# The modulation's last twenty chunks move from TensorE ahead of the first norm to VectorE dots inside the first merge

**Profiler page.** One profiled execution on the slowest core, in us unless ns is written; L12 is line 12 of the kernel. 1 busy time (PEld: TensorE's weight loads), 2 busy tenths in 40 slices (PEclk: granted clock), 3 DMA queues, 4 the chain that ended last, 5 costly groups with the idle time before them and its releaser, 6 DMA issues.

```text
span 5324.5 us, 41915 instructions
## 1 busy us (share of the span) xinstructions
PE 4551.0 (85%) x12488; PEld 2149.7 (40%) x12488; DVE 3200.5 (60%) x7837; ACT 1236.4 (23%) x3236; POOL 1425.7 (27%) x1284
## 2 busy tenths in 40 slices
PE   9999999987888878888888779989987887888876
PEld 1466655543333333333333225664433333333332
DVE  3334610137777777777777862461137777777776
ACT  0034510002222222222222221351002222222221
POOL 0000000003444444444444430000004444444443
PEclk9999999998999999999999999989999999999999
DMA  8311011018999999999999992002119999999998
GB/s 345 143 56 55 8 67 47 35 37 356 415 420 420 418 415 413 419 407 422 407 416 422 413 372 104 33 31 86 71 44 420 421 419 415 416 414 415 412 419 358
DMA packets 216649, 1517.84 MB, mean 285 GB/s; under 512 B 25520, under 2 KB 26160, under 8 KB 44432
## 3 DMA queue, kind: packets, MB, share of 16 engines
q0 software_dynamic: 184320, 1342.26, 61.0%
q1 hardware_dynamic: 32048, 173.36, 8.7%
q10 hardware_dynamic: 96, 0.10, 0.0%
HBM read 1510.27 MB, written 5.34 MB: 285 GB/s over the span
## 4 chain that ended last, share of the span: by engine, by line
PE 47%; DMA 30%; DVE 16%; ACT 4%; issue 3%; POOL 0%; SPq 0%; DVEq 0%; ACTq 0%; POOLq 0%
DMA arena<-in_peer_uv,expert_u 30%; PE PS L718 13%; PE PS L657 8%; DVE arena L1219 7%; PE PS L662 4%; PE PS L529 4%; PE PS L594 3%; PE PS L476 3%; PE PS L676 2%; PE PS L546 2%; PE PS L571 2%; PE PS L690 1%; PE PS L603 1%; PE PS L637 1%; ACT arena L918 1%
## 5 line engine op out<-in xcount | busy, mean ns | idle before, releaser
L718 PE MATMUL PS<-arena 128*128 128x512 f32 x5120 | 2425.1, 620 | 628.2 <-ACT arena L918 626.7
L1266 POOL DMA_INDIRECT arena<-in_peer_uv,expert_u x1280 | 1425.5, 1114 | 3868.6 <-DVE expert_u L1175 2036.8
L1219 DVE CUSTOM_DVE_ANT_0 arena<-arena,H 128x1024 f32<-128x1024 f32 x1280 | 1545.2, 1224 | 431.8 <-DMA arena<-in_peer_uv,expert_u 419.6
L718 PEld LDWEIGHTS PS<-arena 128*128 128x128 f32 x5120 | 958.5, 196 | 2017.6 <-issue 1149.2
L913 ACT ACTIVATE arena<-arena 128x2 f32<-128x2 f32 x640 | 130.2, 203 | 2129.5 <-DVE arena L1219 2129.4
L918 ACT ACTIVATE arena<-ident,arena 128x128 f32<-128x128 f32 x1280 | 443.9, 394 | 147.2 <-DVE arena L1222 145.8
L690 PE MATMUL PS<-arena 128*128 128x512 f32 (+1 forms) x768 | 310.1, 521 | 1.4 <-ACT arena L759 1.4
L1121 DVE TENSOR_TENSOR arena<-arena,PS 128x768 f32<-128x768 f32 (+1 forms) x32 | 26.3, 822 | 371.9 <-PE PS L662 371.9
L1222 DVE TENSOR_TENSOR arena<-arena 128x2 f32<-128x2 f32 x640 | 104.0, 162 | 232.6 <-ACT arena L913 232.6
L690 PEld LDWEIGHTS PS<-arena 128*128 128x128 f32 x768 | 145.6, 190 | 177.7 <-issue 175.1
L657 PE MATMUL PS<-arena,H 128*128 128x512 f32 (+1 forms) x576 | 212.2, 525 | 1.9 <-ACT arena L863 1.9
(11 more groups left out here) (131 smaller groups left out, 3776.8 us busy)
## 6 DMA issues: line engine op xcount, KB each, us to landing
arena<-in_ada SPq DMA_DIRECT2D x24, 2048.0 KB
arena<-in_peer_uv,expert_u POOLq DMA_INDIRECT x1280, 13.0
H<-in_wgb SPq DMA_DIRECT2D x8, 2304.0 KB, 8.5
arena<-in_wgb SPq DMA_DIRECT2D x8, 2304.0 KB, 8.6
arena<-in_wqs SPq DMA_DIRECT2D x32, 576.0 KB, 8.3
modb<-mods_d SPq DMA_DIRECT2D x32, 256.0 KB, 7.5
arena<-in_w_tok SPq DMA_DIRECT2D x4, 2048.0 KB, 11.4
arena<-in_wqk SPq DMA_DIRECT2D x8, 1024.0 KB, 4.9
```

Source lines behind the costliest of these rows:

```text
L718: mm = pe.matmul(PS[:, 2 * e + half, :], diag[:, c % DIAGS, :], UV[:, c % RING, D + half * 512:D + (half + 1) * 512], start=x == 0, stop=x ...
L1219: dve.tensor_tensor_reduce(row, row, H[:, k, :], 1.0, 0.0, ALU.mult, ALU.add, act_in[:, e, s:s + 1]).then_inc(u_dot, 1)
L1266: pool.indirect_dma_start(UV[:, c % RING, :], None, t["peer_uv"][l], bass.IndirectOffsetOnAxis(ap=expert_u[:, n % AHEAD, s:s + 1], axis=0) ...
```

**Timings so far.**

| | us |
|---|---|
| median of 3 runs | 5336.0 (5330.0 to 5341.9) |
| profiled execution, its own time | 5326.32 |
| its span in the profile | 5324.5 |
| TensorE busy | 4551.0 (85%) |
| VectorE busy | 3200.5 (60%) |
| ScalarE busy | 1236.4 (23%) |
| GpSimd busy | 1425.7 (27%) |

**Computes.**

```python
for l in range(DEPTH):                       # DEPTH = 2
    mod_l = jax.nn.silu(c) @ ada_w[l] + ada_b[l]          # 1024 -> 6*1024
    mod_c = jax.nn.silu(c_ctx) @ ada_w[l] + ada_b[l]
    sh1, sc1, gt1, sh2, sc2, gt2 = jnp.split(mod_l[:, None, :], 6, axis=-1)
    ...
    h = modulate(rms_norm(x, norm1_g[l]), sh1, sc1)       # norm * (1 + sc) + sh
    ...
    x = x + gt1 * merge_branches(z, ya, yb, yc, w_out[l]) # three sigmoid gates, then @ w_out
    ...
    h2 = modulate(rms_norm(x, norm2_g[l]), sh2, sc2)
    x = x + gt2 * peer_ffn(h2, ...)                       # top 16 experts, rows gathered
```

**Patch.** TensorE computes chunks 0 to 3, which hold the shift and scale of the first norm. The other twenty (80 blocks of 128 outputs) come as transposed weights, one block of 128 outputs x 1024 inputs per transfer, issued by GpSimd into the four buffers of `modb`. VectorE multiplies each block with the row silu(c), held on all partitions in `gt`, and sums along it into one column of `res`; blocks below `BOTH` get a second dot with silu(c_ctx). The dots stand between the steps of the first layer's merge. Then the columns get bias and gain, TensorE transposes them once, ScalarE copies and stores them to `mods_d`, and the out projection follows. `n_lat` is 80 and `n_ctx` is 48. The loop of the merge is unrolled on VectorE. Shifts, scales and gates are loaded whole rows at a time and for the context only where used; the gates of the first part and the second norm's rows are requested after the merge, in both layers. The token weights of the first layer are requested ahead of the first norm's rows.

```diff
+MT = MODS // P
+FIRST, BOTH = 2 * KB, MT + 2 * KB
...
-        ada = [view(4096 * r, KB, 512) for r in range(AR)]
-        mrow = view(4096 * AR, AR, 3 * 512)
-        mout = view((4096 + 1536) * AR, AR, 512)
+        Hf = H[:].rearrange("p a b -> p (a b)")
+        ada = [view(0, KB, 512), view(4096, KB, 512), Hf[:, 0:4096].rearrange("p (k n) -> p k n", n=512), view(20736, KB, 512)]
+        mrow = modb[:].rearrange("p a b -> p (a b)")[:, 0:6 * 512].rearrange("p (a b) -> p a b", b=512)
+        mout = view(8192, AR, 512)
+        c_sig = Hf[:, 4096:6144]
+        junk = view(25088, D)
+        junk_row = Hf[:, 5120:6144]
+        n_lat, n_ctx = 2 * MT - FIRST, BOTH - FIRST
+        res = Hf[:, 4608:4608 + P]
+        res_row = Hf[:, 4736:4736 + P]
+        res_fix = Hf[:, 4864:4864 + n_lat + 3 * KB]
...
+        def streams(i, part):
+
+            return 2 if i < (2 if part == 2 else 3) else 1
+
+        gt_count = [sum(16 * streams(m, 2) for m in range(i + 1)) for i in range(2 * DEPTH)]
...
             sp.dma_start(csil[:], t["cc"]).then_inc(s_cc, 16)
-            for r in range(AR):
+            lat_x = t["x"][0].rearrange("(t p) d -> p t d", p=P)
+            ctx_x = t["ctx"][0].rearrange("(t p) d -> p t d", p=P)
+            for r in range(2):
                 sp.dma_start(ada[r], t["ada"][r]).then_inc(s_ada[r], 16)
-                sp.dma_start(mrow[0:2, r, :], t["mrow"][r]).then_inc(s_ada[r], 16)
+            sp.dma_start(mrow[0:2], t["mrow"]).then_inc(s_mrow, 16)
+            for v in range(2):
+                sp.dma_start(gt[:, v, :], t["cr"][v:v + 1, :].to_broadcast([P, D])).then_inc(s_cr, 16)
+            for r in range(2, AR):
+                sp.dma_start(ada[r], t["ada"][r]).then_inc(s_ada[r], 16)
+            sp.dma_start(X[:, 0:LT, :], lat_x).then_inc(s_x, 16)
+            sp.dma_start(X[:, LT:NT, :], ctx_x).then_inc(s_x, 16)
...
-            with sp.Fori(0, DEPTH * MCH // AR - 1) as i:
-                for r in range(AR):
-                    sp.wait_ge(s_mod, AR * i + (AR + r + 1))
-                    sp.dma_start(ada[r], t["ada"][AR * i + r + AR]).then_inc(s_ada[r], 16)
-                    sp.dma_start(mrow[0:2, r, :], t["mrow"][AR * i + r + AR]).then_inc(s_ada[r], 16)
...
+                for part in parts:
+                    for v in range(streams(2 * l + which, part)):
+                        dst = gt[:, v, :] if part == 2 else modb[:, 2 * v + part, :]
+                        o = l * MODS + (3 * which + part) * D
+                        sp.dma_start(dst, t["mods_d"][v:v + 1, o:o + D].to_broadcast([P, D])).then_inc(signal, 16)
...
+                if l == 0:
+                    sp.wait_ge(s_mst[0], 16 * AR)
+                    shifts_scales(0)
+                    sp.wait_ge(n_ss, 1)
                 sp.dma_start(wqk_first, t["wqk"][l * PAIRS]).then_inc(s_wqk, 16)
-                gate_rows(2 * l)
...
+                    sp.wait_ge(s_mst[1], 32)
+                gate_rows(2 * l)
+                shifts_scales(2 * l + 1)
...
-            with pe.Fori(0, DEPTH * MCH // AR) as i:
-                for r in range(AR):
-                    pe.wait_ge(s_ada[r], 32 * i + 32)
-                    pe.wait_ge(s_mod, AR * i + (r + 1))
-                    for k in range(KB):
-                        mm = pe.matmul(PS[0:2, r, :], csil[:, k, :], ada[r][:, k, :], start=k == 0, stop=k == KB - 1)
-                    mm.then_inc(s_mz, 1)
+            for r in range(AR):
+                pe.wait_ge(s_ada[r], 16)
+                for k in range(KB):
+                    mm = pe.matmul(PS[0:2, r, :], csil[:, k, :], ada[r][:, k, :], start=k == 0, stop=k == KB - 1)
+                mm.then_inc(s_mz, 1)
+            pe.wait_ge(s_mod, AR)
...
+                pe.wait_ge(m_m, 2 + 3 * KB)
+                pe.wait_ge(t_col, 1)
+                pe.transpose(PS[:, 7, 0:P], res, ident[:]).then_inc(t_tr, 1)
...
+            act.wait_ge(s_cr, 32)
+            act.activation(c_sig, gt[:].rearrange("p v d -> p (v d)"), ACT.Sigmoid).then_inc(s_csig, 1)
+            for r in range(AR):
+                act.wait_ge(s_mod, r + 1)
+                act.dma_start(t["mods_d"][:, r * 512:(r + 1) * 512], mout[0:2, r, :]).then_inc(s_mst[0], 16)
...
+                act.wait_ge(t_tr, 1)
+                act.activation(res_row, PS[:, 7, 0:P], ACT.Copy).then_inc(t_row, 1)
+                act.wait_ge(t_row, 1)
+                for v, (at, n) in enumerate(((0, n_lat), (n_lat, n_ctx))):
+                    act.dma_start(t["mods_d"][v:v + 1, FIRST * P:(FIRST + n) * P].rearrange("o (j c) -> (o j) c", c=P),
+                                  res_row[at:at + n]).then_inc(s_mst[1], 16)
...
+            dve.wait_ge(s_csig, 1)
+            c_row = gt[:].rearrange("p v d -> p (v d)")
+            dve.tensor_tensor(c_row, c_row, c_sig, ALU.mult).then_inc(s_crow, 1)
+            dve.wait_ge(s_mrow, 16)
+            for r in range(AR):
+                dve.wait_ge(s_mz, r + 1)
+                row = mout[0:2, r, :]
+                if r < 2:
+                    dve.tensor_tensor(row, PS[0:2, r, :], mrow[0:2, r, :], ALU.add).then_inc(s_mod, 1)
+                else:
+                    step.done(dve.tensor_tensor(row, PS[0:2, r, :], mrow[0:2, r, :], ALU.add))
+                    dve.scalar_tensor_tensor(row, row, 1.0, mrow[0:2, r + 2, :], ALU.add, ALU.mult).then_inc(s_mod, 1)
             dve.wait_ge(s_x, 32)
             for k in range(NT):
-                square(k)
-            modulation(chunks // 2, chunks - chunks // 2)
+                square(k, junk)
+            dve.wait_ge(s_const, 16 * 6)
...
             def merge(l):
                 n = live_tiles(l) * P
                 base = 3 * KB * l
-                with step.loop(KB // 2, 4) as i:
-                    for r in range(2):
-                        for b in range(3):
-                            e = 3 * r + b
-                            gate_b, y = sig[:, e % 2, 0:n], PSF[:, 2048 * (e % 2) + 1024:2048 * (e % 2) + 1024 + n]
-                            row = mT[:, 2 * i + r, 0:n]
-                            dve.wait_ge(m_sig, 6 * i + (base + e + 1))
-                            dve.wait_ge(m_y, 6 * i + (base + e + 1))
-                            if b == 0:
-                                dve.tensor_tensor(row, gate_b, y, ALU.mult).then_inc(m_m, 1)
-                            else:
-                                dve.wait_ge(m_m, 6 * i + (base + e + 2))
-                                step.done(dve.tensor_tensor(mtmp[:, 0:n], gate_b, y, ALU.mult))
-                                dve.tensor_tensor(row, row, mtmp[:, 0:n], ALU.add).then_inc(m_m, 1)
+                if l == 0:
+                    dve.wait_ge(s_crow, 1)
+                for e in range(3 * KB):
+                    b = e % 3
+                    gate_b, y = sig[:, e % 2, 0:n], PSF[:, 2048 * (e % 2) + 1024:2048 * (e % 2) + 1024 + n]
+                    row = mT[:, e // 3, 0:n]
+                    dve.wait_ge(m_sig, base + e + 1)
+                    dve.wait_ge(m_y, base + e + 1)
+                    if b == 0:
+                        dve.tensor_tensor(row, gate_b, y, ALU.mult).then_inc(m_m, 1)
+                    else:
+                        dve.wait_ge(m_m, base + e + 2)
+                        step.done(dve.tensor_tensor(mtmp[:, 0:n], gate_b, y, ALU.mult))
+                        dve.tensor_tensor(row, row, mtmp[:, 0:n], ALU.add).then_inc(m_m, 1)
+                    if l == 0:
+                        for j in range(n_lat * e // (3 * KB), n_lat * (e + 1) // (3 * KB)):
+                            mod_dots(FIRST + j)
+                if l == 0:
+                    mod_columns()
...
+            def mod_columns():
+
+                dve.wait_ge(t_fix, 16)
+                for at, n in ((0, n_lat), (n_lat, n_ctx)):
+                    cols = res[:, at:at + n]
+                    step.done(dve.tensor_tensor(cols, cols, res_fix[:, 0:n], ALU.add))
+                    for m, scale in enumerate((4 * KB, MT + KB, MT + 4 * KB)):
+                        if scale - FIRST < n:
+                            one = cols[:, scale - FIRST:scale - FIRST + KB]
+                            step.done(dve.scalar_tensor_tensor(one, one, 1.0, res_fix[:, n_lat + KB * m:n_lat + KB * (m + 1)],
+                                                               ALU.add, ALU.mult))
+                dve.sem_inc(t_col, 1)
+
+            def mod_dots(j):
+
+                block = modb[:, j % AR, :]
+                dve.wait_ge(t_blk[j % AR], 16 * ((j - FIRST) // AR + 1))
+                if j < BOTH:
+                    o = n_lat + j - FIRST
+                    step.done(dve.tensor_tensor_reduce(junk_row, block, gt[:, 1, :], 1.0, 0.0, ALU.mult, ALU.add, res[:, o:o + 1]))
+                o = j - FIRST
+                step.done(dve.tensor_tensor_reduce(block, block, gt[:, 0, :], 1.0, 0.0, ALU.mult, ALU.add, res[:, o:o + 1]), held=t_dot)
...
+            pool.wait_ge(n_h, NT)
+            for r in range(AR):
```

(83 more changed lines are left out.)

**Predicted.** TensorE was taken to bound both the start, by its modulation matmuls, and the first merge. From 5336 us, 125 us gained at the start and 8 us exposed gave 5219 us, stated as 5218 us, range 5203 to 5240.

**Effect.** The edit saved 2.3% of the run time.

| | before | after |
|---|---|---|
| median, us | 5335.96 (5330.0 to 5341.9, 4 runs) | 5212.6 (5209.81 to 5215.44, 4 runs) |
| ratio | 1 | 0.9769 (95% interval 0.9752 to 0.9786) |
| profiled execution: own time, span | 5326.32, 5324.5 | 5211.28, 5209.5 |
| TensorE busy | 4551.0 | 4422.2 |
| VectorE busy | 3200.5 | 3314.9 |

The change makes the kernel 123.4 us faster by the medians. The two profiled executions differ by 115.0 us, because that of before was quicker than every timed one.

What follows compares the result with a forecast made beforehand.

Steps and rivals of the forecast that it cites:

- The start: Ahead of the first norm: with four of 24 chunks left, the norm starts at 50 to 63 us, likely 57, about 125 us earlier.
- What the rows wait for: Before the first norm: four row loads queue behind inputs and the layer's token weights, about 18 MB, 20 MB with the rows.
- The dots: In the first merge: 128 dots, 157 us of VectorE, stay hidden; a step takes 10.1 us, below TensorE's 15.47 us.
- The exposed end: Before the out projection: the last three or four dots, column fixes and transpose stand exposed, about 8 us.
- The rival, blocks that arrive late: In the merge: late blocks hold the next product, all 157 us are exposed, about 5375 us; chance of slower 0.04.
- The sum: Whole kernel: 5336 - 125 + 8 = 5219 us, stated as 5218 us.
- its two terms: The start's gain of about 125 us and the exposed end's cost of about 8 us.

**Why the prediction was right in its sum, and off in some of its steps.**

The main cause of the measured outcome: ahead of the first norm the kernel no longer spends twenty chunks of modulation on TensorE, and VectorE's replacement hides in the merge. The kernel before with those twenty chunks left out, its shifts, scales and gates read from the other four, and nothing of the change in it, ran at 0.977 of its time, the changed kernel at 0.9769; both start their first token matmul at 72.4 us instead of 199.4 us.

- **The start, forecast 125 us.** The first norm was to start at 57 us instead of 182.68 us; it started at 54.96 us, 127.7 us earlier. The four chunks' last sum ended at 40.7 us, near where the fourth chunk's matmuls ended before, as they must. The forecast took the time of the norm from bytes alone, 20 MB in 50 to 63 us, which is 320 to 400 GB/s. The transfers ran at 411 GB/s on average from 10 to 54.9 us, so the rate was put a little too low; the old start's 320 GB/s were held down by TensorE.
- **What the rows wait for.** I said that the row loads queue behind the layer's token weights. By bytes alone those 5.2 MB would be worth 12.8 us at 411 GB/s. With the rows requested first, the norm started at 50.56 us, only 4.4 us earlier, for the four chunks on TensorE end near 39 us whatever is requested. And 3.0 us of it is the small store ahead of the rows (4.22 to 1.20 us) and only 1.0 us the rows (8.60 to 7.62 us); in the other 0.4 us the chunks ended earlier. So this step of the forecast gave nearly the right time, while its reason held only in part. The Trainium skill's page "DMA: Bandwidth & Descriptors", section "Queues, rings and completion order", has every DMA engine take turns between the queues that it has work for; a store on another queue that is slowed by a loaded one agrees with that.
- **The dots, forecast hidden.** A step of VectorE was put at 10.1 us against 15.47 us of TensorE. A block with both dots took 2.68 us and not 2.45 us, as each dot is also a read of the accumulator (0.08 us) and a wait for its semaphore; a step is then near 10.8 us and stays hidden. The products stayed 15.48 us apart and TensorE was busy for 371 of 371 us, before and after. With every dot taken twice the merge became 34 us longer, and with all dots behind the merge the kernel took 5404.65 us, 1.2% more than the kernel before beside it. So it is the place that makes them free.
- **The exposed end, forecast 8 us.** TensorE's wait ahead of the out projection grew from 2.2 to 9.29 us, 7.1 us: four dots, the column fixes and a transpose. The gates came back from HBM at 965.48 us, while TensorE filled its banks, as forecast.
- **The rival, blocks that arrive late, 5375 us.** Inside the merge they do not: the 76 blocks of 512 KB that were requested there landed in a median of 4.3 us. With the dots packed behind the merge, VectorE did wait 12.6 us for blocks, so the four buffers are enough only with the merge's steps between the dots.
- **The sum, 5218 us against 5212.6 us.** The terms as measured give 5336 - 127.7 + 7.1 = 5215 us. That the forecast came within 6 us is in part luck: its two terms were 3.6 us too pessimistic, while the two traces show other stages taking back 5.6 us that it did not have, so that between the profiled executions the gain ends at 115.0 us. Most of these lie in the second layer ahead of its out projection, 5 us, in its first token matmuls and a later bias load. The kernel with only the front cut has them too, so the moved dots are not their cause; what is stays open. Over six kernels whose code is nearly alike there, that stretch took 679.8 to 694.5 us.
- **The clock, not in the forecast.** TensorE is idle from 39.2 to 57.6 us, and its granted clock reads 0.50 (1.2 GHz) from 44.9 to 54.9 us, and 0.62 on average up to the first token matmul. The Trainium skill's page "TensorE: Matmul & The Clock Gate", section "Part 1: The HAM clock gate", says that "the default state is throttled, and activity releases the throttle"; the trace agrees. At the start this cost under 1 us: before, the granted clock was 0.59 over the norm (182.6 to 199.4 us), norm to first token matmul took 16.7 us against 17.5 us now, and the first 96 token matmuls took 34.64 us in both. Later it shows twice, by 1.9 us each: in the merge's first matmuls (granted 0.63, before 1.00) and in the second layer's first token matmuls (granted 0.88 over 3091.5 to 3110 us, before 1.00 over 3211 to 3230 us).

**What to carry to other kernels.**

Small products that only later stages need should not stand ahead of the first stage: look for a long stage bound by another engine, compare the idle time per step there with the work per step to be moved, and put the moved work behind that step's own, so that the bound engine never waits for it. What shows is the part behind the last step, and the stage's double buffering seems to forgive a little more than the sum per step says (34 us lost with every dot taken twice, where that sum gave 55 us). When the start is shortened so far, the next bound is the small store and the loads that the first norm waits for, and what is requested ahead of them then matters, on other queues too (4.4 us here).

**What the runs showed of the hardware.**

- A store of 4 KB on ScalarE's queue took 4.22 us to land while SyncE's queue still moved 5 MB of weights, and 1.20 us when these were requested later.
- VectorE's work rose by 151 us and the transfers by over 100 GB/s beside TensorE's 371 us of matmuls, and these took as long as before; VectorE's dots on transposed weights took the experts' 1.22 us.
- The same attention of layer 2 took 275.7 to 285.7 us in one execution each of six kernels that leave it alone, with granted clocks of 0.90 to 0.87; up to 2.8 us of that is its bias load landing later. Such a spread is larger than the exposed end of this change.
